# Out-projection in passes of 3, 3 and 2 token tiles, with the next unit's parts in front of the evacuation copies

## The chip, the cores and the metric

The kernel runs on one core of a Trainium2 chip. Its time is the device time of one execution in microseconds, the median of several runs. The engines of the core are TensorE (PE), VectorE (DVE), ScalarE (ACT), GpSimd (POOL) and SyncE (SP). Each works through a queue of its own in program order, and they meet only at semaphores. PSUM, into which PE accumulates, has eight banks of 128 x 512 float32.

## The reference

One layer of a hybrid encoder over 1024 tokens of width 1024: a feed-forward block (FFN), a mixer and a second FFN, each between two RMS norms and with a residual.

```python
x = x + 0.5 * rmsnorm(swiglu(rmsnorm(x, g_ffn1_pre), w1_gate, w1_up, w1_down), g_ffn1_post)
h = rmsnorm(x, g_mix_pre)
z = h @ w_in                       # pool channels, q, k, v
mix = concat(pool_mixer(z), attention_mixer(z)) @ w_out
x = x + rmsnorm(mix, g_mix_post)
x = x + 0.5 * rmsnorm(swiglu(rmsnorm(x, g_ffn2_pre), w2_gate, w2_up, w2_down), g_ffn2_post)
```

The change touches the product with `w_out` (1024 x 1024), the residual and the norm behind it, and the first steps of the second FFN. All is float32; every product is made of three matmuls of split operands (high x high, high x low, low x high).

## The kernel before

The 1024 tokens are 8 tiles of 128 rows. The out-projection (`project_out` on each engine) runs in three passes over the 8 blocks of 128 rows of `w_out`. A pass holds the token tiles of one entry of `OUT_TILES` (line 121), (0,1,2), (3,4) and (5,6,7), in PSUM: tile m of the pass in banks 2m and 2m+1, one for each half of 512 columns. A step of 8 blocks x 3 passes is a unit n, 0 to 23. Unit n of three tiles is 18 matmuls of 512 columns, one of two tiles is 12 (`out_unit`, line 2467). PE starts a unit when `lo_done` says that both its operands are split.

ACT makes the high parts, DVE the low ones: `out_hi(n)` (line 1143) and `out_lo(n)` (line 1710) split the block of `w_out` (from `raw`, into one of three slots of `ring`) and the tokens' block of `mixT` (into `mhi` and `mlo`, three slots too). While PE runs unit n, both engines make the parts of unit n+2. The high part of unit n+2 waits on `used` until PE has finished unit n-1, whose slot it takes. SP loads the blocks of `w_out` four units ahead (line 686).

At the end of a pass the tiles are copied from PSUM to `y` (`evac_mix`, lines 1147 and 1714): ACT takes the left half of each tile, DVE the right one. All but the last tile of a pass are released by `mix_fin` within the last unit, the last one by `used`. The first unit of the next pass waits at each tile for the copies that free its banks (line 2481).

Each tile then goes through these steps, in loops over n that place them by hand in the tables of lines 151 and 152, n being the unit that PE runs meanwhile:

- `OUT_SQ1`: ACT sums the squares of y (`sq1`); POOL turns them into a factor
- `OUT_Z`: DVE multiplies y by the gains (`scale_y`, line 1270)
- `OUT_NEW`: DVE makes the new residual (`x_new`, line 1278) from the loaded old one
- `OUT_SQ2`: ACT stores the new residual, loads the old one of tile i+2, and sums squares again (`sq2`, line 837); POOL makes the second factor
- `OUT_NORM`: DVE norms the tile in place (`x_norm`, line 1287); it also waits until the store of the same rows has landed
- `OUT_TURN`: before unit n PE transposes the tile into banks 6 and 7 (`turn_x`, line 2053); ACT takes the high part (`x_hi`, line 845) and copies it (`x_copy`, line 852), and DVE takes the low part behind the copy (`x_lo`, line 1297)

Tiles 0 to 3 go through all of it in the loop, tile 4 up to the second squares. `last_mixed` (lines 1179 and 1745) does the rest: the copies of the last pass, tiles 5, 6 and 7 up to their norms, and the tails of the gate and up weights (`hi_tail`, `lo_tail`; tails X and Y of ACT stand at n = 21 and 22 of the loop already). The second FFN starts with tail products on PE (`tail_product`, line 2085), the first of which needs bank 7, hence turned tile 3 split by DVE. Between them stand the transposes of tiles 4 to 7 (`turn_second`, line 2062), the first two into banks 2 and 0. The full products begin with `product(1, 0)`, called product (0,0) here, at line 2168.

## Time and profile before

| | us |
|---|---|
| median of 3 runs | 1683.01 (1682.83 to 1684.64) |
| the profiled execution | 1682.97 |
| its span | 1681.2 |
| PE busy in it | 1661.3 |
| DVE, ACT, POOL busy | 1129.4, 705.7, 637.5 |

The span runs from the first to the last instruction of the profiled execution; the 1.8 us around it belong to the time as well. In the trace a start time counts from the start of the span. Matmuls overlap in the pipeline: each is recorded with 0.39 us, but the next starts 0.23 us behind it. The out-projection lies between about 947 and 1048 us, its passes 1 and 2 between 988.5 and 1048.05 us. A row of the timeline is start, duration, engine, line, operation, tile written <- tiles read with shapes, and count; in brackets the idle time of the engine before it and what ended that.

### The profile page before, as it was taken

What the parts mean: (1) busy time and instruction counts of PE and PEld (TensorE: products, weight loads), DVE (VectorE), ACT (ScalarE), POOL (GpSimd) and SP (SyncE); (2) the same over time, 40 slices, a digit from 0 to 9 for tenths busy, and PEclk for the clock granted to TensorE, in tenths of its full rate; (3) what the DMA queues carried; (4) which work ended last, traced back from release to release, by engine and by line L of the source; (5) the groups of instructions that cost most, each with busy time, mean ns of one, the idle gap of its engine ahead of it and who ended that gap; (6) DMA issues with size and microseconds to landing.
All of it is one profiled execution on the core that took longest, in us unless ns stands there. A gap on an engine that the chain in (4) does not pass through costs nothing. (4 is left out here: it accounts for less than half of the span.)

```text
span 1681.2 us, 21483 instructions
## 1 busy us (share of the span) xinstructions
PE 1661.3 (99%) x7843; PEld 1364.1 (81%) x7843; DVE 1129.4 (67%) x1413; ACT 705.7 (42%) x1250; POOL 637.5 (38%) x485
## 2 busy tenths in 40 slices
PE   7999999999999999999999999999999999999998
PEld 6888888888877888888778788888888888888886
DVE  7866666656679695433656788986565566668878
ACT  7433333333353464432455657633333333354454
POOL 3465555444274030106301121456454445347111
PEclk9999999999999999999999999999999999999999
DMA  7142223331973364433311266224322323494362
GB/s 222 49 137 95 94 94 104 126 121 70 305 243 100 121 189 136 134 105 96 89 53 38 65 215 209 91 85 133 124 94 94 118 95 113 143 322 140 106 230 102
DMA packets 161864, 218.67 MB, mean 130 GB/s; under 512 B 13088, under 2 KB 99296, under 8 KB 161760
## 3 DMA queue, kind: packets, MB, share of 16 engines
q1 hardware_dynamic: 153856, 189.51, 35.3%
q10 hardware_dynamic: 7056, 25.10, 4.3%
q0 software_dynamic: 848, 2.69, 0.5%
q8 instruction: 63, 1.03, 0.3%
q14 instruction: 41, 0.34, 0.1%
HBM read 162.87 MB, written 52.95 MB: 128 GB/s over the span
## 5 line engine op out<-in xcount | busy, mean ns | idle before, releaser
L2168 PE MATMUL ps<-xg,ring 128*128 128x512 f32 x1120 | 436.3, 390 | 0.8 <-DVE uu L1352 0.4
L2170 PE MATMUL ps<-xg,ring 128*128 128x512 f32 x1120 | 435.8, 389 | 0.0
L2169 PE MATMUL ps<-xg,ring 128*128 128x512 f32 x1120 | 435.7, 389 | 0.0
L2168 PEld LDWEIGHTS ps<-xg,ring 128*128 128x128 f32 x1120 | 210.2, 188 | 45.4 <-DVE ring L1242 1.8
L2169 PEld LDWEIGHTS ps<-xg,ring 128*128 128x128 f32 x1120 | 210.3, 188 | 43.5
L2170 PEld LDWEIGHTS ps<-xg,ring 128*128 128x128 f32 x1120 | 210.2, 188 | 43.5
L2239 PE MATMUL ps<-ring 128*128 128x512 f32 x584 | 229.3, 393 | 0.6 <-DVE ring L1250 0.6
L2241 PE MATMUL ps<-ring 128*128 128x512 f32 x584 | 227.4, 389 | 0.0
L2240 PE MATMUL ps<-ring 128*128 128x512 f32 x584 | 227.3, 389 | 0.0
L747 ACT ACTIVATE ring<-t_sum 128x512 fp32r<-128x512 f32 x160 | 100.2, 630 | 280.1 <-PE ps L2170 158.7
L1259 DVE TENSOR_TENSOR ring<-raw,ring 128x1024 fp32r<-128x1024 f32 x64 | 82.1, 1282 | 133.9 <-ACT ring L781 133.9
L1851 POOL TENSOR_TENSOR t_sum<-raw 128x512 f32<-128x512 f32 x80 | 112.9, 1431 | 129.7 <-DVE ring L1242 114.3
L1242 DVE TENSOR_TENSOR ring<-t_sum,ring 128x512 fp32r<-128x512 f32 x160 | 151.7, 957 | 14.8 <-ACT ring L747 14.6
L1873 POOL TENSOR_TENSOR u_a<-hst 128x512 f32<-128x512 f32 x40 | 65.9, 1648 | 236.2 <-DVE hst L1377 236.2
L1818 POOL TENSOR_SCALAR ms<-ss 128x1 f32<-128x1 f32 x44 | 23.1, 526 | 316.9 <-ACT junk_d L816 109.2
L1250 DVE TENSOR_TENSOR ring<-st_op,ring 128x1024 fp32r<-128x1024 f32 x66 | 118.1, 1794 | 31.2 <-ACT ring L763 31.1
L2239 PEld LDWEIGHTS ps<-ring 128*128 128x128 f32 x584 | 109.6, 188 | 27.8 <-DVE ring L1250 4.5
L1242 DVE TENSOR_TENSOR ring<-raw,ring 128x512 fp32r<-128x512 f32 x120 | 128.0, 1066 | 4.0 <-ACT ring L747 4.0
L2241 PEld LDWEIGHTS ps<-ring 128*128 128x128 f32 x584 | 109.6, 188 | 22.9
L2280 PE MATMUL ps<-xe,ring 128*128 128x512 f32 x320 | 127.6, 399 | 0.0
L2240 PEld LDWEIGHTS ps<-ring 128*128 128x128 f32 x584 | 109.7, 188 | 22.0
L2282 PE MATMUL ps<-xe,ring 128*128 128x512 f32 x320 | 125.0, 391 | 0.0
(226 smaller groups left out, 2756.2 us busy)
## 6 DMA issues: line engine op xcount, KB each, us to landing
st_op<-hd_dram SPq DMA_DIRECT2D x148, 256.0 KB, 2.7
raw<-in_w_gate_dram SPq DMA_DIRECT2D x20, 1024.0 KB, 6.4
raw<-in_w_up_dram SPq DMA_DIRECT2D x20, 1024.0 KB, 5.4
raw<-in_w_in_dram SPq DMA_DIRECT2D x40, 512.0 KB, 3.8
hd_dram<-u_b SPq DMA_DIRECT2D x64, 256.0 KB, 6.3
hd_dram<-hst SPq DMA_DIRECT2D x48, 256.0 KB, 6.4
raw<-in_w_out_dram SPq DMA_DIRECT2D x24, 512.0 KB, 3.8
hd_dram<-u_a SPq DMA_DIRECT2D x42, 256.0 KB, 6.3
```

Source lines behind the costliest of these rows:

```text
L747: act.activation(small(m % RING, 0), src, ACT.Copy).then_inc(hi_done, 4 if m == M_FRONT - 1 else 1)
L1242: dve.tensor_tensor(small(m % RING, 1), src, small(m % RING, 0).bitcast(F32), ALU.subtract)\
L1250: a = dve.tensor_tensor(lo, src, hi.bitcast(F32), ALU.subtract)
L1851: pool.tensor_tensor(t_tile(n, t), x, y, ALU.subtract).then_inc(t_done, 1)
L2168: pe.matmul(acc, hi[:, a, :], x_hi, start=(a == 0 and not more), stop=False, skip_group_check=more)
L2169: pe.matmul(acc, hi[:, a, :], x_lo, start=False, stop=False, skip_group_check=more)
L2170: mm = pe.matmul(acc, lo[:, a, :], x_hi, start=False, stop=(a == HALF_D - 1), skip_group_check=more)
L2239: pe.matmul(acc, s_hi, w_hi, start=(j == 0 and not top), stop=False, skip_group_check=top)
L2240: pe.matmul(acc, s_hi, w_lo, start=False, stop=False, skip_group_check=top)
L2241: return pe.matmul(acc, s_lo, w_hi, start=False, stop=(j == PAIRS - 1), skip_group_check=top)
L2280: pe.matmul(ps[:, bank, :], hi[:, a, :], x_hi, start=(a == 0), stop=False)
L2282: mm = pe.matmul(ps[:, bank, :], lo[:, a, :], x_hi, start=False, stop=(a == DT - 1))
```

## The change

Pass 1 takes three tiles, (3,4,5), and pass 2 two, (6,7). A table gives the banks: pass 2 puts tile 6 in banks 2 and 3 and tile 7 in banks 0 and 1, so its first tile waits for the copies of tile 4 and its second for those of tile 3. On ACT and DVE, the parts of unit n+2 stand in front of the copies at the end of a pass instead of behind them. The tables of the norm steps have new places. In `last_mixed`, ACT takes the squares of tile 5 in front of the copies of tiles 6 and 7, and DVE begins with the scaling of tile 5. `turn_second` waits for the copies of tile 6 before it writes banks 2 and 3, and of tile 7 before banks 0 and 1. POOL's queue and SP's loads are as before.

```diff
--- before.py
+++ after.py
@@ -118,7 +118,8 @@
 RAW_SLOTS = 4
 IN_UNITS = (POOL_DIM + 3 * N_HEADS * HEAD) // P
 OUT_UNITS = DT
-OUT_TILES = [(0, 1, 2), (3, 4), (5, 6, 7)]
+OUT_TILES = [(0, 1, 2), (3, 4, 5), (6, 7)]
+OUT_BANK = [(0, 2, 4), (0, 2, 4), (2, 0)]
 
 
 def down_step(d):
@@ -148,8 +149,8 @@
 Q_FFN, Q_MIX = (0, 16), 8
 R_FFN, R_MIX = (0, 16), 8
 
-OUT_SQ1, OUT_Z, OUT_NEW, OUT_SQ2 = (7, 8, 9, 17, 18), (8, 10, 13, 17, 19), (9, 11, 15, 18, 21), (11, 13, 16, 19, 22)
-OUT_NORM, OUT_TURN = (12, 14, 17, 20), (16, 18, 20, 22)
+OUT_SQ1, OUT_Z, OUT_NEW, OUT_SQ2 = (7, 8, 9, 15, 16), (8, 9, 11, 16, 19), (9, 10, 12, 18, 20), (10, 11, 13, 19, 21)
+OUT_NORM, OUT_TURN = (11, 12, 14, 20), (13, 15, 18, 22)
 EARLY = len(OUT_SQ1)
 
 FILL, FILL_BANK = (6, 0, 8, 3, 14), (5, 5, 5, 5, 6)
@@ -1150,18 +1151,18 @@
                         act.wait_ge(mix_fin, sum(len(t) - 1 for t in OUT_TILES[:part]) + b + 1)
                     else:
                         act.wait_ge(used, OUT_U0 + OUT_UNITS * (part + 1))
-                    act.activation(y_tile(i)[:, 0:HALF], ps[:, 2 * b, :], ACT.Copy).then_inc(mix_act, 1)
+                    act.activation(y_tile(i)[:, 0:HALF], ps[:, OUT_BANK[part][b], :], ACT.Copy).then_inc(mix_act, 1)
 
             def project_out():
                 x_load(R_MIX)
                 x_load(R_MIX + 1)
                 for n in range(3 * OUT_UNITS - 1):
-                    if n % OUT_UNITS == OUT_UNITS - 1:
-                        evac_mix(n // OUT_UNITS)
                     if n + 2 == OUT_EARLY:
                         out_x_hi(n + 2)
                     elif OUT_EARLY < n + 2 < 3 * OUT_UNITS:
                         out_hi(n + 2)
+                    if n % OUT_UNITS == OUT_UNITS - 1:
+                        evac_mix(n // OUT_UNITS)
                     for i in range(HT):
                         if n == OUT_TURN[i]:
                             x_hi(Q_FFN[1] + i, 6)
@@ -1178,8 +1179,9 @@
 
             def last_mixed():
 
+                sq1(R_MIX + EARLY, junk_f[:, :], mixed)
                 evac_mix(2)
-                for i in range(EARLY, NT):
+                for i in range(EARLY + 1, NT):
                     sq1(R_MIX + i, junk_f[:, :], mixed)
                 hi_tail(1, Z_T)
                 for i in range(EARLY, NT - 1):
@@ -1717,17 +1719,17 @@
                         dve.wait_ge(mix_fin, sum(len(t) - 1 for t in OUT_TILES[:part]) + b + 1)
                     else:
                         dve.wait_ge(used, OUT_U0 + OUT_UNITS * (part + 1))
-                    dve.tensor_copy(y_tile(i)[:, HALF:D], ps[:, 2 * b + 1, :]).then_inc(mix_dve, 1)
+                    dve.tensor_copy(y_tile(i)[:, HALF:D], ps[:, OUT_BANK[part][b] + 1, :]).then_inc(mix_dve, 1)
 
             def project_out():
                 dve.wait_ge(g_in, 64)
                 for n in range(3 * OUT_UNITS - 1):
-                    if n % OUT_UNITS == OUT_UNITS - 1:
-                        evac_mix(n // OUT_UNITS)
                     if n + 2 == OUT_EARLY:
                         out_x_lo(n + 2)
                     elif OUT_EARLY < n + 2 < 3 * OUT_UNITS:
                         out_lo(n + 2)
+                    if n % OUT_UNITS == OUT_UNITS - 1:
+                        evac_mix(n // OUT_UNITS)
                     for i in range(EARLY):
                         if n == OUT_Z[i]:
                             scale_y(R_MIX + i, g_post_r)
@@ -1741,10 +1743,10 @@
                 lo_tail(1, X_T)
 
             def last_mixed():
+                scale_y(R_MIX + 5, g_post_r)
                 lo_tail(1, Y_T)
                 x_norm(Q_FFN[1] + EARLY - 1, g_pre_r)
                 evac_mix(2)
-                scale_y(R_MIX + 5, g_post_r)
                 x_new(R_MIX + 5)
                 scale_y(R_MIX + 6, g_post_r)
                 x_new(R_MIX + 6)
@@ -2072,8 +2074,8 @@
                     pe.wait_ge(xlo_done, 3 - i)
                     pe.wait_ge(xcopy_done, 3 - i)
                 else:
-                    pe.wait_ge(mix_act, 7 - i)
-                    pe.wait_ge(mix_dve, 7 - i)
+                    pe.wait_ge(mix_act, 7 + i)
+                    pe.wait_ge(mix_dve, 7 + i)
                 src = xn_tile(p, HT + i)
                 for a in range(DT):
                     mm = pe.transpose(ps[:, bank + a // 4, a % 4 * P:(a % 4 + 1) * P], src[:, a * P:(a + 1) * P],
@@ -2478,12 +2480,12 @@
                         pe.wait_ge(pT_dve, NTILES)
                     if n == 0 and (m, c) == (2, 1):
                         tr_copied(pe, TR_NAT[1])
-                    if l == 0 and part and c == 0 and m < len(OUT_TILES[part - 1]):
-                        i = OUT_TILES[part - 1][m]
+                    if l == 0 and part and c == 0:
+                        i = OUT_TILES[part - 1][OUT_BANK[part - 1].index(OUT_BANK[part][m])]
                         pe.wait_ge(mix_act, i + 1)
                         pe.wait_ge(mix_dve, i + 1)
                     hi, lo = (h[:, b, m * P:(m + 1) * P] for h in hs_out)
-                    acc, cols = ps[:, 2 * m + c, :], slice(c * HALF, (c + 1) * HALF)
+                    acc, cols = ps[:, OUT_BANK[part][m] + c, :], slice(c * HALF, (c + 1) * HALF)
                     pe.matmul(acc, hi, big(b, 0)[:, cols], start=(l == 0), stop=False)
                     pe.matmul(acc, hi, big(b, 1)[:, cols], start=False, stop=False)
                     mm = pe.matmul(acc, lo, big(b, 0)[:, cols], start=False, stop=(l == OUT_UNITS - 1))
```

## Rows read from the trace of the kernel before

**Rows 1.** The page: busy time of TensorE and others; granted clock in 40 slices.

```profile
PE 1661.3 (99%) x7843; PEld 1364.1 (81%) x7843; DVE 1129.4 (67%) x1413; ACT 705.7 (42%) x1250; POOL 637.5 (38%) x485
...
PEclk9999999999999999999999999999999999999999
```

**Rows 2.** TensorE's waits, whole span: for whom, us in total, times, longest.

```profile
PE ps L2487 <- DVE mlo L1707: 0.5, 1, 0.5
...
PE ps L2487 <- DVE y L1720: 0.4, 1, 0.4
...
PE ps L2168 <- DVE uu L1352: 0.4, 1, 0.4
```

**Rows 3.** Timeline of TensorE, at the two waits (columns as told above).

```profile
991.86 0.50 PE L2487 MATMUL ps<-ring,mhi 128*128 128x512 f32 x1 [0.51 <-DVE mlo L1707]
...
1012.52 0.47 PE L2487 MATMUL ps<-ring,mhi 128*128 128x512 f32 x1 [0.42 <-DVE y L1720]
```

**Rows 4.** Timeline of VectorE and ScalarE, in front of the first wait.

```profile
985.95 0.69 DVE L1720 COPY y<-ps 128x512 f32<-128x512 f32 x1 [0.73 <-PE ps L2489]
...
988.67 0.60 ACT L1153 ACTIVATE y<-ps 128x512 f32<-128x512 f32 x1 [0.76 <-PE ps L2489]
...
989.16 1.05 ACT L781 ACTIVATE ring<-raw 128x1024 fp32r<-128x1024 f32 x1
...
990.25 1.23 DVE L1259 TENSOR_TENSOR ring<-raw,ring 128x1024 fp32r<-128x1024 f32 x1 [0.89 <-ACT ring L781]
...
991.39 0.42 DVE L1707 TENSOR_TENSOR mlo<-mixT,mhi 128x256 fp32r<-128x256 f32 x1
```

**Rows 5.** Timeline of TensorE: last transposes, start of unit 22, first tail product.

```profile
1038.96 1.04 PE L2053 MATMUL ps<-ident,y 128*128 128x128 f32 x8
...
1039.76 0.47 PE L2487 MATMUL ps<-ring,mhi 128*128 128x512 f32 x1
...
1048.05 1.98 PE L2112 MATMUL ps<-xg,tail_w 128*128 128x512 f32 x8
```

**Rows 6.** Groups of VectorE by line, 983 to 1066 us: busy us, mean ns.

```profile
L1259 DVE TENSOR_TENSOR ring<-raw,ring 128x1024 fp32r<-128x1024 f32 x17 | 20.7, 1219 | 4.3 <-ACT ring L781 4.3
...
L1278 DVE SCALAR_TENSOR_TENSOR y<-y,r,x_buf 128x1024 f32<-128x1024 f32 x8 | 10.2, 1279 | 0.8 <-POOL r L1820 0.8
...
L1270 DVE TENSOR_TENSOR y<-y,g_post_r 128x1024 f32<-128x1024 f32 x8 | 9.8, 1220 | 1.0 <-ACT junk_f L816 1.0
...
L1287 DVE SCALAR_TENSOR_TENSOR y<-y,r,g_pre_r 128x1024 f32<-128x1024 f32 x6 | 7.7, 1281 | 0.9 <-POOL r L1820 0.9
```

**Rows 7.** Timeline of ScalarE and VectorE: splits and copies of turned tiles.

```profile
1022.43 1.07 ACT L845 ACTIVATE xg<-ps 128x512 fp32r<-128x512 f32 x2
...
1041.01 1.03 ACT L852 ACTIVATE y<-ps 128x1024 f32<-128x1024 f32 x1
...
1042.95 1.07 ACT L732 ACTIVATE tail_w<-raw 128x1024 fp32r<-128x1024 f32 x1
...
1042.14 1.29 DVE L1297 TENSOR_TENSOR xg<-ps,xg 128x512 fp32r<-128x512 f32 x2 [3.03 <-ACT y L852]
```

**Rows 8.** Timeline behind the last pass, up to product (0,0).

```profile
1051.91 1.28 DVE L1278 SCALAR_TENSOR_TENSOR y<-y,r,x_buf 128x1024 f32<-128x1024 f32 x1 [0.77 <-POOL r L1820]
...
1054.16 1.06 ACT L837 ACTIVATE junk_f<-y 128x1024 f32<-128x1024 f32 x1 [0.69 <-issue]
...
1058.36 1.28 DVE L1287 SCALAR_TENSOR_TENSOR y<-y,r,g_pre_r 128x1024 f32<-128x1024 f32 x1 [0.44 <-POOL r L1820]
...
1059.57 1.28 DVE L1278 SCALAR_TENSOR_TENSOR y<-y,r,x_buf 128x1024 f32<-128x1024 f32 x1
...
1066.46 0.50 PE L2168 MATMUL ps<-xg,ring 128*128 128x512 f32 x1
```

**Rows 9.** Transfers of residual tiles in this stretch: loads; then loads and stores together.

```profile
DMA to landing us min/median/max: 3.8/5.2/6.4
...
DMA to landing us min/median/max: 2.9/4.5/6.4
```

## Prediction

> **What bounds the kernel now.** I read four views in this order. First the busy shares: TensorE (PE) is busy for 1661.3 us of a 1681.2 us span, and its granted clock stays at the upper level, 2.4 GHz, in every slice [rows 1]. So the time is the sum of PE's matmuls plus whatever PE is made to wait. The change neither adds nor removes a matmul: 8 units of (3+3+2) tiles are as many as 8 units of (3+2+3). It can act only through PE's waits.
>
> Second, who PE waited for. In the whole out-projection two waits are listed, 0.5 us on the low part of the unit's mixed rows and 0.4 us on an evacuation copy [rows 2]. Third, where these stand in PE's order of time: at the start of the second unit of pass 1, and after the transposes that stand in front of pass 2 [rows 3]. Fourth, what ScalarE (ACT) and VectorE (DVE) did in front of the first wait: ACT started the high part of that unit at 989.16, only after the third evacuation copy, DVE followed at 990.25 and 991.39, and PE went on at 991.86 [rows 4].
>
> **What can be gained.** The reader needs PE's pace first. From 1039.76 to 1048.05 PE ran two units of 18 matmuls in 8.29 us [rows 5]. I take 0.2265 us for one and 0.13 us for the restart behind transposes or a wait. A unit of three tiles is then 4.08 us, one of two tiles 2.72 us. A recorded matmul lasts 0.39 us, so an idle gap hides 0.16 us more of lost pace. The first wait costs 0.51 + 0.16 + a restart of 0.1 = 0.77 us, the second 0.42 + 0.16 and about 0.1 at its restart = 0.68 us. Both go: with the parts of unit 9 in front of the copies, ACT can start them when unit 6 is done. That is about 984.7: DVE's first copy starts at 985.95 [rows 4], six matmuls (1.36) and 0.2 behind the start of unit 7, and ACT follows the end of a unit by 0.3. They are ready over 3 us before PE wants them. The copy moves on DVE from 985.95 to about 987.4, and PE wants its bank 4.08 behind the start of unit 7, at 988.5. At the second boundary the parts of unit 17 are ready before unit 16 starts, and the bank that unit 16 writes first is that of tile 4, copied about 0.4 us ahead. **Gain 1.45 us.** Nothing else in PE's queue in front of the last pass is late.
>
> **What the last pass has to carry.** It shrinks from eight units of 4.08 to eight of 2.72 us, but still holds the norm steps of tiles 3 and 4 and the splits of two transposed tiles. Here I walk through both queues, with T the start of unit 16. DVE's operations cost their mean less 0.08 us, since the next starts that much before the recorded end: low part of the weights 1.14, scaling 1.13, new residual 1.20, norm 1.20 [rows 6], split of a transposed tile 1.20 (1.29 recorded at 1042.14, [rows 7]), low part of a two-tile row block 0.34 (0.42 recorded, [rows 4]).
>
> ACT ends pass 1 with the copy of tile 5, from T+0.20 to T+0.69. Behind it stand the high split of turned tile 1 (0.96), its copy (0.90), the sum of squares of tile 3 (1.04), and only then the high part of unit 18, at T+3.59 [rows 7]. The split is two operations, 1.07 together, and ACT's next starts 0.1 before the recorded end; copy and square together are 1041.01 to 1042.95, 1.94, of which the copy is 0.90 (1.03 less 0.1 or so). DVE starts the low part 1.09 later (989.16 to 990.25 in [rows 4]), at T+4.68. From there DVE has no gap up to the norm of tile 3, which the change puts behind the parts of unit 22: five pairs of low parts (5 x 1.48 = 7.40), two scalings (2.26), one new residual (1.20), one split (1.20), in all 12.06. The norm starts at T+16.74, and PE can transpose its result 1.33 later, at **T+18.07**. PE itself gets there after six units (16.31), one set of transposes (0.80) and a restart (0.13), at T+17.24. **New wait 0.8 us.** In the kernel before, PE did not wait there; the units were longer.
>
> Next is the first tail product of the second feed-forward. It needs bank 7, which DVE frees with the split of turned tile 3. From the start of the norm of tile 3: new residual of tile 4 at +1.20; its store and the next load are issued when it ends, and the square starts 2.25 after it started (1051.91 to 1054.16 in [rows 8]); the square takes 1.04, the high tail part 0.95, the high split 0.96, then the copy, whose start DVE's split follows by 1.13 (1041.01 to 1042.14 in [rows 7]), and PE can start 1.34 later. That is 8.87. PE arrives there after transposes (at 1.33 and 0.80 long), a restart and 24 matmuls (5.44), 7.70. **New wait 1.2 us.** Before, this split was done 4.6 us ahead.
>
> Then the second transposes of that stage, tile 5. From DVE's split of turned tile 3 at X (PE's tail product starts at X+1.34), DVE's queue holds: the split 1.20, tail part 1.13, scaling 1.13, tail part 1.13, norm 1.20, two evacuation copies (0.60 each), new residual 1.20, scaling 1.13, new residual 1.20, tail part 1.13, scaling 1.13. These sum to 12.78; then the norm of tile 5, and PE 1.33 behind it: X+14.11. PE arrives at X+1.34 + 5.57 + 0.80 + 5.57 = X+13.3. **New wait 0.8 us**, and 1.0 if the norm waits for GpSimd's factor (before, it started 4.2 us after its square, 1054.16 to 1058.36 [rows 8]; here 2.1 to 4.2 are possible). I take 1.0.
>
> Last, the new residual of tile 7. It needs its load, issued about 0.5 us ahead of the square of tile 5. ACT reaches that square behind the copy of tile 6 (X+5.8, 0.74 until ACT sees it), the squares of tiles 6 and 7 (1.3 and 1.05), the third tail part and two DMA issues (1.3): X+10.2. So the load is issued at about X+9.7. Loads of this kind landed in 3.8, 5.2 and 6.4 us (least, median, most) [rows 9]: at X+13.5, 14.9, 16.1. DVE is free for it at about X+14.1. In the profile of before, product (0,0) starts 6.89 us after this operation (1059.57 to 1066.46 [rows 8]), which gives X+21.8 (21.0 to 23.0), or 20.5 us after the start of the tail products (19.7 to 21.7). Before, it was 1066.46 - 1048.05 = 18.41 us. **This stretch costs 2.1 us more (1.3 to 3.3)**, with the wait of 1.0 within it.
>
> **Sum.** -1.45 + 0.8 + 1.2 + 2.1 = **+2.65 us**. Behind product (0,0) the chains of all engines start from this same residual, so I carry the shift through unchanged; PE's remaining waits there are too small to absorb it (the longest is 0.4 us, [rows 2]). The profiled execution of before took 1682.97 us (span 1681.2 and 1.8 around it), 0.04 below the median of 1683.01. **Forecast 1685.6 us.**
>
> Unknown costs. The norm of tile 3 also waits for the store of the same rows: issued when its residual ends, at T+11.5, wanted at T+16.7, so 5.2 us, against 2.9, 4.5 and 6.4 for stores and loads of these rows together [rows 9]: 0 to 1.2 us, taken as 0 by the median. The parts of unit 18 are ready at T+6.3 and wanted at T+6.2, those of unit 19 at T+8.9 and T+9.1: 0 to 0.3 us in all, taken as 0. Transfers of the tail weights are issued later, but the first is out at T+10.3 and wanted at T+21; the weights of unit 23 are out at T+8.9 and wanted at T+14.9: 0 for all.
>
> [...]
>
> **Rivals.** (a) *No queue builds up and the gain stays.* It would do so if DVE reached the norm of tile 3 before T+15.9, 0.8 us sooner than the walk says, and the two-tile rest after the last pass then shortened the way to product (0,0). For it: my steps of 1.1 to 1.2 us are means of one execution, and twelve of them stand in a row, so that 0.07 us less for each would do. Against it: the walk finds no gap between unit 18's low part and that norm. It gives 1682.97 - 1.45, less at most 0.3 for the small wait in front of product (0,0): 1681.2 to 1681.5 us. Up to zero net cost I count as this case. Chance 0.18. (b) *Landings decide*, and the change is slower by over 0.2%. Place: the store of tile 3 in front of its norm, and the load of tile 7 in front of its residual. The point is a store that lands over 5.2 us after its issue; the load delays its residual from 4.4 us on, and brings the sum over 0.2% from 6.0 us on. At the longest landings, +1.2 each: 1685.6 + 2.4 = 1688.0; either one gives 1686.8. For it: both fall into a stretch with weight, tail and residual transfers side by side, and 6.4 us was seen for both. Chance 0.22. (c) *The move doesn't do what it says:* the parts of unit 9 are still late because their weights have not landed when ACT turns to them. Against it: four slots of weights are loaded ahead. The gain is then 0.7 and the time 1686.4. Chance 0.04. The forecast case, 0 to +3.4 us, has 0.56.
>
> **How the numbers follow.** A measurement of this kernel tells about 0.2%, 3.4 us, from no change: below 1679.6 is faster, above 1686.4 slower. Faster would need more than all of PE's waits in this part, so 0.01. Slower holds case (b) and half of (c): 0.23. Same: 0.76. The range reaches into (a) down to 1682.0 and into (b) up to 1687.6, and leaves out about 0.1 on either side.
>
> **What would show it.** Right: no wait of PE at the start of units 9 and 16; the last unit of the out-projection starting to close about 0.6 us sooner than before; a PE wait on y of the norm line in front of the transposes before unit 22, one on the split (or the copy) in front of the first tail product, one in front of the second transposes of that stage; DVE without a gap from unit 18's parts to the norm of tile 3. The load of tile 7 issued over 8 us after the tail products start. Wrong: DVE idle inside the last pass, or the tail products starting less than 7 us behind the last transposes of the pass.

## The result, and the profile after

The changed kernel takes 1687.01 us (median of 22 runs, 1685.72 to 1688.76), the kernel before 1683.22 (22 runs, 1682.07 to 1685.06). The ratio is 1.0022, with a 95% interval of 1.0016 to 1.0027: slower by 3.8 us, just over what a measurement of this kernel can tell from no change. It lies inside the forecast range and 1.4 us above the forecast value. The profiled execution has a span of 1684.8 us, 3.6 more than before, and PE is as busy as it was (1661.5 us), at full granted clock in every slice: the loss is all waits.

These are TensorE's waits in the changed kernel between 980 and 1125 us (engine, line, tile, what it waited for; us in total, times, longest). They answer [rows 2].

```profile
PE ps L2081 <- DVE y L1289: 1.7, 1, 1.7
PE ps L2055 <- DVE y L1289: 1.4, 1, 1.4
PE ps L2114 <- DVE xg L1299: 1.2, 1, 1.2
PE ps L2170 <- DVE ring L1244: 0.5, 2, 0.3
```

Both waits of [rows 2] in the out-projection are gone, and three others stand in their place. TensorE's timeline says where: transposes before units 18 and 22, first tail product, transposes of tiles 4 and 5, product (0,0). It answers [rows 3, 5, 8].

```profile
1028.34 1.04 PE L2055 MATMUL ps<-ident,y 128*128 128x128 f32 x8
...
1041.76 1.09 PE L2055 MATMUL ps<-ident,y 128*128 128x128 f32 x8 [1.36 <-DVE y L1289]
...
1049.50 2.06 PE L2114 MATMUL ps<-xg,tail_w 128*128 128x512 f32 x8 [1.18 <-DVE xg L1299]
...
1055.03 1.03 PE L2081 MATMUL ps<-ident,y 128*128 128x128 f32 x8
...
1063.20 1.10 PE L2081 MATMUL ps<-ident,y 128*128 128x128 f32 x8 [1.67 <-DVE y L1289]
...
1069.96 0.50 PE L2170 MATMUL ps<-xg,ring 128*128 128x512 f32 x1 [0.20 <-DVE ring L1244]
```

VectorE in the last pass has no gap from unit 18's low part (1027.60) to the end of unit 22's (1039.71), and then one of 0.7 us, ended by GpSimd's factor. It answers [rows 6, 7].

```profile
1027.60 1.23 DVE L1261 TENSOR_TENSOR ring<-raw,ring 128x1024 fp32r<-128x1024 f32 x1 [0.62 <-ACT ring L782]
...
1037.02 1.22 DVE L1272 TENSOR_TENSOR y<-y,g_post_r 128x1024 f32<-128x1024 f32 x1
1038.15 1.22 DVE L1261 TENSOR_TENSOR ring<-raw,ring 128x1024 fp32r<-128x1024 f32 x1
1039.29 0.42 DVE L1709 TENSOR_TENSOR mlo<-mixT,mhi 128x256 fp32r<-128x256 f32 x1
1040.42 1.28 DVE L1289 SCALAR_TENSOR_TENSOR y<-y,r,g_pre_r 128x1024 f32<-128x1024 f32 x1 [0.71 <-POOL r L1822]
...
1047.95 1.29 DVE L1299 TENSOR_TENSOR xg<-ps,xg 128x512 fp32r<-128x512 f32 x2 [3.58 <-ACT y L853]
...
1061.86 1.28 DVE L1289 SCALAR_TENSOR_TENSOR y<-y,r,g_pre_r 128x1024 f32<-128x1024 f32 x1 [0.44 <-POOL r L1822]
1063.06 1.28 DVE L1280 SCALAR_TENSOR_TENSOR y<-y,r,x_buf 128x1024 f32<-128x1024 f32 x1
```

**One distance for all runs.** The attention part, which is the same in all these kernels, ends up to 1.8 us sooner or later from one execution to the next, so start times of different kernels can't be set beside each other. What can is a distance inside one trace. I take it from the last pair of coefficient matmuls in pass 0 (before unit 6) to product (0,0). In the kernel before that is 979.86 to 1066.46, 86.60 us; in the changed one 979.79 to 1069.96, 90.17. The difference, 3.57 us, is the whole of the span's 3.6. There is one profiled execution of each kernel, and two of the kernels norm3_first and reordered; these two pairs differ by 0.54 and 0.04 us in this distance.

### The profile page after: what moved, and what is told of

It reads as the page before. It is cut to its first block and busy times, and to the rows that moved or that the text cites. A ratio compares the mean times of both kernels' runs of the same rounds, so it can differ in the third digit from the quotient of the medians.

```text
span 1684.8 us, 21484 instructions
## 1 busy us (share of the span) xinstructions
PE 1661.5 (99%) x7843; PEld 1363.3 (81%) x7843; DVE 1130.5 (67%) x1413; ACT 705.7 (42%) x1250; POOL 636.6 (38%) x485
```

## The experiments

The table gives the distance just described, the difference to the kernel before, and the timed ratio, each to runs of the kernel before on the same chip. Its median was 1683.4 beside parts_only, copies_first, norm3_first and new3_early; 1683.69 beside norm3_again, turn3_first, three_moves and reordered; 1683.55 beside tile5_first, reordered_again and reordered_2.

| kernel | distance, us | to before | median, us | ratio to before (95%) |
|---|---|---|---|---|
| before | 86.60 | | 1683.22 | |
| changed | 90.17 | +3.57 | 1687.01 | 1.0022 (1.0016 to 1.0027) |
| parts_only | 86.95 | +0.35 | 1683.24 | 1.0000 (0.9990 to 1.0009) |
| copies_first | 91.42 | +4.82 | 1687.74 | 1.0027 (1.0017 to 1.0037) |
| norm3_first | 90.90 | +4.30 | 1687.96 | 1.0026 (1.0014 to 1.0037) |
| norm3_again | 91.44 | +4.84 | 1687.33 (one) | |
| new3_early | 90.14 | +3.54 | 1687.13 | 1.0021 (1.0012 to 1.0030) |
| turn3_first | 88.80 | +2.20 | 1685.24 | 1.0009 (1.0000 to 1.0018) |
| three_moves | 87.56 | +0.96 | 1684.53 | 1.0006 (0.9997 to 1.0015) |
| tile5_first | 88.93 | +2.33 | 1686.46 | 1.0016 (1.0007 to 1.0025) |
| reordered | 85.70 | -0.90 | 1682.34 | 0.9990 (0.9981 to 0.9999) |
| reordered_again | 85.74 | -0.86 | 1681.82 | 0.9991 (0.9982 to 1.0000) |
| reordered_2 | 85.62 | -0.98 | 1684.82 | 1.0003 (0.9994 to 1.0012) |

### The order of parts and copies alone

In the kernel before, on ScalarE and, alike, on VectorE:

```diff
-                    if n % OUT_UNITS == OUT_UNITS - 1:
-                        evac_mix(n // OUT_UNITS)
                     if n + 2 == OUT_EARLY:
                         out_x_hi(n + 2)
                     elif OUT_EARLY < n + 2 < 3 * OUT_UNITS:
                         out_hi(n + 2)
+                    if n % OUT_UNITS == OUT_UNITS - 1:
+                        evac_mix(n // OUT_UNITS)
```

> The kernel before with one part of the change alone: the parts of unit n+2 in front of the copies; tiles (0,1,2), (3,4), (5,6,7) and all tables as before. Theory 1 (parts late behind the copies cost PE 0.77 us at unit 9, and the order alone is only good where VectorE has room): no wait of PE at unit 9, but at the start of unit 16 the copy of tile 3 on VectorE now stands behind the parts of unit 17 (1.14 + 0.47 us), so that PE waits about 1.6 us longer there than the 0.4 us of before. Together about +0.8 us. Rival (the order of parts and copies brings the whole gain by itself): both waits gone, -1.4 us.

No wait at unit 9, and at the start of pass 2 one of 1.60 us in place of the 0.42 of [rows 3]. TensorE's timeline of this kernel:

```profile
1013.16 0.47 PE L2487 MATMUL ps<-ring,mhi 128*128 128x512 f32 x1 [1.60 <-DVE y L1720]
```

So at the end of a two-tile pass VectorE has no room, and what is put in front of its copies comes off PE's time at the pass boundary: -0.77 and +1.18, near the measured +0.35 of distance. Theory 1 held in direction, at less than half of its +0.8; the order alone brings nothing.

### The copies first again

In the changed kernel, the same swap backwards.

```diff
+                    if n % OUT_UNITS == OUT_UNITS - 1:
+                        evac_mix(n // OUT_UNITS)
                     if n + 2 == OUT_EARLY:
                         out_x_hi(n + 2)
                     elif OUT_EARLY < n + 2 < 3 * OUT_UNITS:
                         out_hi(n + 2)
-                    if n % OUT_UNITS == OUT_UNITS - 1:
-                        evac_mix(n // OUT_UNITS)
```

> The changed kernel with the copies put back in front of the parts; tiles 3, 3, 2 and tables as changed. Theory 1 (VectorE's queue in the last pass is fixed to the end of pass 1, not to PE): PE waits 0.5 us (idle) at unit 9 and about 0.6 us at unit 17 again, 1.5 us together, but the wait in front of the transposes before unit 22 shrinks by the 0.7 us of the second, so the time is +0.8 us against the changed kernel. Rival (each wait adds to the end): +1.5 us.

Its timeline of TensorE around the last pass:

```profile
1026.06 0.50 PE L2489 MATMUL ps<-ring,mhi 128*128 128x512 f32 x1 [0.51 <-DVE mlo L1709]
...
1028.93 1.04 PE L2055 MATMUL ps<-ident,y 128*128 128x128 f32 x8
...
1030.23 0.50 PE L2489 MATMUL ps<-ring,mhi 128*128 128x512 f32 x1 [0.27 <-DVE mlo L1709]
...
1042.78 1.09 PE L2055 MATMUL ps<-ident,y 128*128 128x128 f32 x8 [1.37 <-DVE y L1289]
```

Both theories missed. Unit 9 has no wait here, although its parts stand behind the copies: unit 8 now has three tiles, 4.08 us instead of 2.72, and that alone covers them, as the order alone did in parts_only. The order of parts and copies pays at unit 17 (0.51 of idle time) and at unit 18 (0.27), in front of the two-tile pass. And the wait before unit 22 did not shrink (1.37 against 1.36): ScalarE's parts of unit 17 now stand behind its copies too, so its queue, and VectorE's behind it, moved back with PE. +1.25 us against the changed kernel, where +0.8 and +1.5 were expected.

### The norm of tile 3 in front of the parts of unit 22

```diff
+                    if n == OUT_NORM[3]:
+                        x_norm(Q_FFN[1] + 3, g_pre_r)
                     if n + 2 == OUT_EARLY:
                         out_x_lo(n + 2)
...
-                        if i < HT and n == OUT_NORM[i]:
+                        if i < HT - 1 and n == OUT_NORM[i]:
                             x_norm(Q_FFN[1] + i, g_pre_r)
```

> The changed kernel with one step moved: VectorE norms tile 3 in front of the parts of unit 22 instead of behind them. Theory 1 (VectorE's queue alone sets the wait of 1.4 us in front of the transposes before unit 22): the norm starts at about 1038.2, the wait is gone, -1.5 us at the first tail product or, as far as the parts of unit 22 follow later, -1.4. Theory 2 (GpSimd's factor for that norm, whose first operation took 3.1 us in the changed kernel while VectorE had two-input operations back to back, sets it as well): the norm starts where the factor is ready. If VectorE's waiting leaves GpSimd free, that is about 1039, a wait of PE of 0.1 us at the transposes and 0.5 us at unit 22; -0.8 us. If not, 1040.4 as before, and PE waits longer, for the parts of unit 22 now stand behind the norm: +0.6 us.

VectorE's timeline of this kernel:

```profile
1036.85 1.22 DVE L1272 TENSOR_TENSOR y<-y,g_post_r 128x1024 f32<-128x1024 f32 x1
1039.57 1.28 DVE L1289 SCALAR_TENSOR_TENSOR y<-y,r,g_pre_r 128x1024 f32<-128x1024 f32 x1 [1.49 <-DMA xs_dram<-y]
```

And the store among its DMA issues of 1034 to 1036 us (KB, us from issue to landing):

```profile
xs_dram<-y ACTq DMA_DIRECT2D x1, 512.0 KB, 5.2
```

Queue alone would have let the norm start at 1038.0. The factor would have too, near enough: it was there at 1038.8. What ended the gap of 1.49 us is the store of tile 3, issued at 1034.30 and landed 5.2 us later. PE's wait before unit 22 fell from 1.36 to 0.67 us, but the parts of unit 22 and the residual of tile 4 now stood behind a norm that waited; PE lost 0.38 us at unit 22 and 1.96 in front of the tail products, and the distance grew by 0.7 us (by 1.3 in a second execution, norm3_again). So three things are due at nearly the same moment: queue, factor and store. Theory 1 fell, theory 2 had the direction for the wrong cause.

### Residual and squares of tile 3 one unit earlier

```diff
-(9, 10, 12, 18, 20), (10, 11, 13, 19, 21)
+(9, 10, 12, 17, 20), (10, 11, 13, 18, 21)
```

> The changed kernel with new residual and second squares of tile 3 one unit earlier (units 17 and 18 instead of 18 and 19), so that the factor for its norm has some 2 us more. Theory 1 (queue alone): nothing gained, the norm starts behind the parts of unit 22 as before, PE waits 1.4 us. Theory 2 (the factor adds 0.7 us to the queue's 0.8): the norm starts at 1039.6 to 1039.8, and PE's idle time in front of the transposes falls from 1.36 to about 0.7 us; -0.6 us in all.

Idle time before unit 22 fell to 0.78 us, as theory 2 said, and the norm followed unit 22's parts without a gap. In the end nothing was gained: PE's transposes before unit 22 came only 0.28 us nearer to those before unit 18 (13.14 against 13.42), since ScalarE's squares now stood in front of unit 21's high part, and the wait in front of the transposes of tile 5 grew from 1.7 to 1.9. What this run does show is why the factor was late. GpSimd's first operation for tile 3 in the changed kernel, in norm3_first and in new3_early, one fence for each:

```profile
1036.64 3.12 POOL L1820 TENSOR_SCALAR ms<-ss 128x1 f32<-128x1 f32 x1 [5.93 <-ACT junk_f L838]
```

```profile
1036.47 1.65 POOL L1822 TENSOR_SCALAR ms<-ss 128x1 f32<-128x1 f32 x1 [5.93 <-ACT junk_f L838]
```

```profile
1036.28 0.19 POOL L1820 TENSOR_SCALAR ms<-ss 128x1 f32<-128x1 f32 x1 [4.47 <-ACT junk_f L838]
```

It is one operation on one column, the first of the two that make the factor. In the changed kernel it ends at 1039.76, 0.05 us after VectorE's row of two-input operations does (1039.29 + 0.42 above). In norm3_first it ends at 1038.12, 0.05 us after the last of them before VectorE's gap (1036.85 + 1.22). In new3_early VectorE was then in the split of turned tile 2, whose one input is in PSUM, and it took 0.19 us. VectorE's timeline of new3_early:

```profile
1035.45 1.28 DVE L1299 TENSOR_TENSOR xg<-ps,xg 128x512 fp32r<-128x512 f32 x2
```

The Trainium skill, "SBUF — State Buffer", Who interferes with whom, says that a VectorE instruction with two inputs in SBUF shuts out a GpSimd instruction that reads SBUF, and that whichever comes first holds the ports. The three rows agree. The first two add that GpSimd can stay shut out over several such instructions in a row, and not only over one. But it is not always so. GpSimd's first operation for tile 6 in the changed kernel:

```profile
1055.76 0.52 POOL L1820 TENSOR_SCALAR ms<-ss 128x1 f32<-128x1 f32 x1 [3.84 <-ACT junk_f L817]
```

It ended at 1056.28, 0.05 us after one VectorE instruction of this kind (1054.96 + 1.27), while the next, the scaling at 1056.15, was already running. What decides whether it gets in between two of them, no run here shows.

### Turned tile 3 first on ScalarE

```diff
-                        if n == OUT_TURN[i]:
+                        if n == (*OUT_TURN[:3], OUT_TURN[3] - 1)[i]:
```

> The changed kernel with one step moved on ScalarE: the high split and the copy of turned tile 3 stand in front of the store and the squares of tile 4 and of the first tail part, not behind them. Theory 1 (the second wait, 1.2 us in front of the first tail product, is ScalarE's order): that wait is gone and the tail products start 1.3 us sooner behind the last transposes; the third wait (1.7 us, in front of the transposes of tile 5) stays as it is, since VectorE's queue starts as much sooner; in all -1.3 us against the changed kernel. Rival (the third wait hangs on GpSimd's factors and the squares of tiles 6 and 7, which do not move): the third wait grows by what the second loses, nothing gained.

TensorE's timeline of this kernel, from the transposes before unit 22 to those of tile 5:

```profile
1042.20 1.09 PE L2055 MATMUL ps<-ident,y 128*128 128x128 f32 x8 [1.36 <-DVE y L1289]
...
1048.60 1.98 PE L2114 MATMUL ps<-xg,tail_w 128*128 128x512 f32 x8
...
1062.25 1.09 PE L2081 MATMUL ps<-ident,y 128*128 128x128 f32 x8 [1.72 <-DVE y L1289]
```

The second wait is gone, the other two are as they were, and the distance is 1.37 us shorter. That wait was ScalarE's order and nothing else. Theory 1 held to 0.1 us.

### The three moves together

> The changed kernel with three moves: residual and squares of tile 3 one unit earlier, its norm in front of the parts of unit 22, turned tile 3 in front of the squares of tile 4 on ScalarE. Theory 1 (queue order): first and second wait gone, but for up to 0.5 us at unit 22, the third about as before; product (0,0) 2.3 us sooner than in the changed kernel relative to the start of unit 16, time about 1685. Rival (store of tile 3 in front of its norm: it landed 5.2 us after its issue in the run with the norm moved): the norm starts no sooner than 15.3 us after the start of unit 16, so that PE waits 0 to 0.3 us at the transposes and 0.4 us at unit 22.

No wait is listed before unit 22 or in front of the tail products (transposes at 1028.65 and 1040.90, tail at 1047.38 us); the third is left, 1.62 us. The distance is 2.61 us shorter than in the changed kernel, of which 1.37 is the move on ScalarE. On top of it, the two moves of tile 3, of which one brought nothing and one lost by itself, bring 1.2 us. With the residual one unit earlier the norm, at 1038.99, waits for nothing: the factor was there at 1036.30, and the store, issued at 1033.30, had landed in 4.8 us. Not shown is what the pair brings without the move on ScalarE, or the norm's move with that move alone: in norm3_first the loss stood in front of the tail products, which is the wait that the move on ScalarE takes away.

### The third wait: tile 5 first

On top of the three moves:

```diff
                 sq1(R_MIX + EARLY, junk_f[:, :], mixed)
                 evac_mix(2)
+                x_store(R_MIX + EARLY)
+                x_load(R_MIX + EARLY + 2)
+                sq2(Q_FFN[1] + EARLY, junk_f[:, :])
                 for i in range(EARLY + 1, NT):
...
                 scale_y(R_MIX + 5, g_post_r)
+                x_new(R_MIX + 5)
                 lo_tail(1, Y_T)
                 x_norm(Q_FFN[1] + EARLY - 1, g_pre_r)
                 evac_mix(2)
-                x_new(R_MIX + 5)
```

> The kernel with the three moves, and tile 5's steps in front of those of tiles 6 and 7: its residual straight behind its scaling on VectorE, its store, load and squares straight behind the copies on ScalarE, both its factors ahead of the others on GpSimd. The place of its norm in VectorE's queue stays. Theory 1 (the third wait is VectorE's queue and, on top, about 1.1 us for GpSimd's factor, which stands behind those of tiles 6 and 7): the norm no longer waits for the factor, the wait in front of the transposes of tile 5 falls from 1.6 to about 0.5 us and product (0,0) comes 1.1 us sooner. Rival (the load of tile 7 sets product (0,0)): the wait falls, but product (0,0) moves by less than 0.3 us against the kernel with three moves, unless the load is issued as much sooner. As the load is issued some 5 us sooner here, the trace has to tell: the load must have landed well ahead of the residual of tile 7.

On GpSimd, both factors of tile 5 stand in front of those of tiles 6 and 7. VectorE's timeline of this kernel, from the scaling of tile 5 to its norm:

```profile
1047.62 1.23 DVE L1275 TENSOR_TENSOR y<-y,g_post_r 128x1024 f32<-128x1024 f32 x1 [0.76 <-ACT junk_f L817]
1049.62 1.28 DVE L1283 SCALAR_TENSOR_TENSOR y<-y,r,x_buf 128x1024 f32<-128x1024 f32 x1 [0.77 <-POOL r L1827]
...
1053.15 1.28 DVE L1725 COPY y<-ps 128x512 f32<-128x512 f32 x2
1055.10 1.23 DVE L1275 TENSOR_TENSOR y<-y,g_post_r 128x1024 f32<-128x1024 f32 x1 [0.67 <-ACT junk_f L817]
1057.10 1.29 DVE L1283 SCALAR_TENSOR_TENSOR y<-y,r,x_buf 128x1024 f32<-128x1024 f32 x1 [0.77 <-POOL r L1827]
...
1060.57 1.28 DVE L1292 SCALAR_TENSOR_TENSOR y<-y,r,g_pre_r 128x1024 f32<-128x1024 f32 x1
```

The norm no longer waits for its factor, as expected, and yet the wait in front of tile 5's transposes is still 1.38 us (1.62 without this change, 0.5 expected), and the distance is 1.4 us longer. Nothing lies between a tile's own steps any more, so VectorE waits for squares and factors three times more (0.77, 0.67, 0.77), and the copy of tile 6 comes so late that PE also waits 1.43 us in front of the transposes of tile 4. Theory 1 was right on what the norm waited for and wrong on what its removal is worth, with all else that this edit moves. The rival is out: the load of tile 7 was issued at 1051.36, its residual ran at 1061.77. In the changed kernel itself that load was issued at 1056.68 and landed in 5.4 us, at 1062.1, while VectorE reached the residual at 1063.06.

### A new order that beats both

Passes, banks and the order of parts and copies as changed; from unit 16 on both queues are written out. ScalarE takes the squares of tile 5 inside the last pass and turned tile 3 ahead of the squares of tile 4. GpSimd follows the order of the squares. VectorE's queue from unit 16 on, as written in the new kernel:

```python
                out_lo(18)
                scale_y(R_MIX + 3, g_post_r)
                out_lo(19)
                x_new(R_MIX + 3)
                out_lo(20)
                out_lo(21)
                x_lo(Q_FFN[1] + 2, 6, copied=True)
                scale_y(R_MIX + 4, g_post_r)
                x_norm(Q_FFN[1] + 3, g_pre_r)
                out_lo(22)
                x_new(R_MIX + 4)
                out_lo(23)
                scale_y(R_MIX + 5, g_post_r)
                x_lo(Q_FFN[1] + 3, 6, copied=True)
                lo_tail(1, X_T)
...
                evac_mix(2)
                x_new(R_MIX + 5)
                x_norm(Q_FFN[1] + 4, g_pre_r)
                lo_tail(1, Y_T)
                scale_y(R_MIX + 6, g_post_r)
                x_new(R_MIX + 6)
                scale_y(R_MIX + 7, g_post_r)
                x_new(R_MIX + 7)
                x_norm(Q_FFN[1] + 5, g_pre_r)
                lo_tail(1, Z_T)
                x_norm(Q_FFN[1] + 6, g_pre_r)
                x_norm(Q_FFN[1] + 7, g_pre_r)
```

> Passes of 3, 3 and 2 and parts in front of copies as in the changed kernel, with the steps of tiles 3 to 7 in a new order on all three engines from unit 16 on, worked out from the two queues: squares of tile 5 and its scaling inside the last pass, parts of unit 21 in front of the split of turned tile 2, norm of tile 3 in front of the parts of unit 22, residuals of tiles 5 to 7 ahead of the norms of tiles 5 and 6. Theory 1 (all that the change loses is order): no wait of PE over 0.4 us between unit 9 and product (0,0), which starts 41.9 us after unit 16 (47.0 in the changed kernel); 1.6 us below the kernel before, 1681.6. Rival (VectorE's work does not fit into the shorter last pass, whatever the order): at least 1.5 us of waits remain in some place and the time is not below the kernel before.

TensorE's timeline of this kernel (transposes before units 18 and 22, tail, transposes of tiles 4 and 5, product (0,0), transposes of tile 6, product (1,0), which is `product(1, 1)` in the code):

```profile
1029.15 1.04 PE L2082 MATMUL ps<-ident,y 128*128 128x128 f32 x8
...
1041.04 1.04 PE L2082 MATMUL ps<-ident,y 128*128 128x128 f32 x8
...
1047.82 2.06 PE L2141 MATMUL ps<-xg,tail_w 128*128 128x512 f32 x8 [0.26 <-ACT tail_w L733]
...
1053.35 1.04 PE L2108 MATMUL ps<-ident,y 128*128 128x128 f32 x8
...
1059.71 1.03 PE L2108 MATMUL ps<-ident,y 128*128 128x128 f32 x8
...
1066.30 0.39 PE L2197 MATMUL ps<-xg,ring 128*128 128x512 f32 x1
...
1069.03 1.03 PE L2108 MATMUL ps<-ident,xn 128*128 128x128 f32 x8
...
1070.52 0.49 PE L2197 MATMUL ps<-xg,ring 128*128 128x512 f32 x1 [0.45 <-DVE ring L1261]
```

One wait of 0.26 us is listed up to product (0,0), which starts 42.6 us after unit 16 (41.9 expected, 47.1 in the changed kernel, both by the transposes before unit 18 less 5.44). The same work on VectorE fits into the shorter pass, so the rival is out: what the change lost was order. The ratio is 0.9990; the same kernel beside other runs gave it again:

> The reordered kernel once more, beside the others of this call, since its gain of 0.1% is near what a measurement can tell. If the gain is real, 1.0 to 1.7 us below the kernel before again; if it was chance, within 0.5 us of it.

0.9991 (0.9982 to 1.0000), 1.7 us below the kernel before beside it. The interval of the first run just clears 1, that of the second touches it; with the distance of 85.70 and 85.74 against 86.60 I take a gain of about 1 to 1.7 us as real. It is of the size of the smallest difference that these intervals can tell.

### The load of the up weights

In the reordered kernel PE waits 0.45 us at product (1,0) (0.29 in the kernel before), and ScalarE waited 5.85 us for the up weights just ahead of it. Their load is held back until the third tail is split. The edit splits it two steps sooner and, besides, puts the low part of product (0,0) in front of the norm of tile 7, instead of behind it in `first_steps`.

```diff
                 scale_y(R_MIX + 7, g_post_r)
+                lo_tail(1, Z_T)
+                x_norm(Q_FFN[1] + 5, g_pre_r)
                 x_new(R_MIX + 7)
-                x_norm(Q_FFN[1] + 5, g_pre_r)
-                lo_tail(1, Z_T)
                 x_norm(Q_FFN[1] + 6, g_pre_r)
+                lo_g(1, 0)
                 x_norm(Q_FFN[1] + 7, g_pre_r)
```

> The reordered kernel with three steps of VectorE moved again: the low part of the third tail two steps earlier, so that the up weights are loaded about 2.3 us sooner (ScalarE waited 5.9 us for them and PE 0.45 us at product (1,0)), and the low part of product (0,0) in front of the norm of tile 7. If the load is what PE waits for there: the wait of 0.45 us in front of product (1,0) is gone or halved and the time is 0.5 us below the reordered kernel. If it is not: same time, or up to 0.5 us more, since the norms of tiles 5 and 7 come later.

ScalarE's wait for the load fell to 2.5 us, but PE waits more. TensorE's timeline of this kernel, at the transposes of tile 6 and product (1,0):

```profile
1071.01 1.07 PE L2110 MATMUL ps<-ident,xn 128*128 128x128 f32 x8 [1.42 <-DVE y L1333]
...
1072.71 0.50 PE L2199 MATMUL ps<-xg,ring 128*128 128x512 f32 x1 [0.64 <-DVE ring L1261]
```

VectorE stood idle for 2.17 us in front of the part of product (0,0) and started it at 1064.50; the norm of tile 7, whose factor was there at 1063.68, and the splits stood behind it and came late. The distance of 85.62 ends at product (0,0) and doesn't hold this loss. The median is 1684.82, 3.0 us above the reordered kernel beside it (1681.82).

This run moves two things at once and can't say whether the load matters. The two executions of the reordered kernel can. ScalarE's first split of up weights in reordered, and then in reordered_again:

```profile
1069.11 1.15 ACT L748 ACTIVATE ring<-raw 128x512 fp32r<-128x512 f32 x2 [5.85 <-DMA raw<-in_w_up_dram]
```

```profile
1066.35 1.15 ACT L748 ACTIVATE ring<-raw 128x512 fp32r<-128x512 f32 x2 [4.19 <-DMA raw<-in_w_up_dram]
```

The same load of 1 MB landed 8.3 us after its issue in the first and 6.5 us in the second. In the first PE went from product (0,0) to product (1,0) in 4.22 us, in the second in 3.52 without a wait. So the landing of this load is worth up to 0.7 us here.

### The clock behind a wait

> The same kernel as the one with the norm of tile 3 moved, looked at once more, for PE's clock: in the first look its granted clock fell to 0.50 behind a wait of 1.96 us in front of the tail products, and 16 matmuls there took 1.7 us longer. If the fall belongs to this pattern of waits, it is there again. If it is an accident of one execution, the clock stays at 1.00 and the 16 matmuls take 3.6 us.

The windows of norm3_first (us of the stretch; busy us and count of each engine; then granted clock, DMA share, GB/s):

```profile
1045.00:1050.00 5.00, 3.15 (x14) 2.25 (x13) 1.43 (x3) 5.00 (x8) 0.74 (x2) 1.00 0.70 244
1050.00:1052.00 2.00, 1.89 (x7) 1.55 (x8) 2.00 (x2) 1.42 (x4) 1.38 (x2) 0.77 0.00 1
1052.00:1054.00 2.00, 2.00 (x6) 1.63 (x5) 2.00 (x3) 0.00 (x0) 0.53 (x1) 0.50 0.00 0
1054.00:1056.00 2.00, 2.00 (x9) 1.59 (x9) 2.00 (x4) 0.86 (x1) 0.00 (x0) 0.87 0.66 171
```

And of norm3_again:

```profile
1050.00:1052.00 2.00, 1.97 (x9) 1.66 (x10) 2.00 (x3) 1.33 (x4) 1.47 (x2) 1.00 0.00 0
1052.00:1054.00 2.00, 2.00 (x11) 1.65 (x10) 2.00 (x3) 0.00 (x0) 0.45 (x1) 1.00 0.00 0
```

The same kernel, the same waits (1.96 and 2.05 us idle in front of the tail products): in one execution the clock fell to 1.2 GHz and 16 matmuls took 5.3 us, in the other it stayed at 2.4 GHz and they took 3.7. No cost shows in the distance, which is 90.90 us with the fall and 91.44 without it: the slower stretch took the place of the third wait, which is 1.94 us in the second execution and none in the first.

## Why the prediction was right, and where it was off

The forecast was +2.65 us, by its steps; the distance says +3.57. That is in the stated range, and beyond the 0 to +3.4 us of the forecast case.

| step of the sum | forecast | measured |
|---|---|---|
| waits at units 9 and 16 go | -1.45 | -1.35 |
| wait before unit 22 | +0.8 | +1.55 |
| wait in front of the tail products | +1.2 | +1.32 |
| tail products to product (0,0) | +2.1 (20.5 against 18.41) | +2.05 (20.46) |

The measured values come from the rows above. From the coefficient matmuls to unit 16 (1028.34 - 5.44 = 1022.90) are 43.11 us; before it was 32.66, to which eight more tiles of six matmuls (10.87) and one more set of transposes with its restart (0.93) add up to 44.46. The transposes before unit 22 came at 1041.76, and PE could have been there about 11.87 us after 1028.34, at 1040.21 (in the reordered kernel, without a wait, 1029.15 to 1041.04 are 11.89). The tail started at 1049.50; 1041.76 + 0.85 + 5.57 is 1048.18.

**The gain** had the right size and half a wrong cause. The sum put the share of unit 9 down to the order of parts and copies. Parts_only and copies_first show that either the order or the longer unit 8 takes that wait away by itself; in the changed kernel the order pays at units 17 and 18, for which the forecast had no term.

**The wait before unit 22** was the mis-sized term: 0.8 for 1.55. The walk through VectorE's queue was right to 0.1 us: it put the end of unit 22's parts at T+16.7, and with T = 1022.90 they ended at 1039.7, T+16.8. What it left out is that GpSimd's factor could be later than VectorE. It asked only whether the store would be. The store landed 5.2 us after its issue, just at the bound of 5.2 that the prediction gave; the factor came 0.7 us after it. The trace of before had a sign of this. GpSimd's small operations lasted 0.19 to 2.94 us in its out-projection, and one factor took 4.84 us by itself:

```profile
1000.21 1.82 POOL L1818 TENSOR_SCALAR ms<-ss 128x1 f32<-128x1 f32 x1 [3.10 <-ACT junk_f L837]
1002.11 2.94 POOL L1820 TENSOR_TENSOR r<-ms,neg_half 128x1 f32<-128x1 f32 x1
```

The prediction priced the factor of tile 5 (2.1 to 4.2 us from square to norm) but not that of tile 3. With 5.0 us (1035.40 to 1040.42) it was beyond both.

**The wait in front of the tail products** came as worked out, and turn3_first took it away by the one move that the walk points to.

**The last stretch** came out at 20.46 for 20.5, but not for the reason given, so this agreement is luck. The forecast had the residual of tile 7 wait for its load, at X+14.9. In the trace the load was there at X+14.1, and the residual ran at X+15.1, because VectorE had waited twice for factors, 0.49 us in front of the residual of tile 6 and 0.44 in front of the norm of tile 5 (X+13.9 for X+12.8). Queue, factor and load are within a microsecond of each other there. And the residual of tile 7 hardly sets the end of the stretch: from the transposes of tile 5 to product (0,0) PE took 6.76 us (1063.20 to 1069.96) with 0.20 idle, and 6.59 in the reordered kernel (1059.71 to 1066.30) with no wait listed. What made the stretch longer is the wait in front of these transposes, which was 1.67 us where the sum had 1.0 us. In tile5_first two such waits, 1.43 and 1.38 us, stood in this stretch.

**The rivals.** (a) fell: the queue formed. (b), landings that decide, was out by a little in the changed kernel, and true as soon as the norm was moved forward (norm3_first). (c) fell: no wait at unit 9. The chance of slower by over 0.2% was 0.23 in the forecast; the measured 0.22% (0.16 to 0.27) ends there, by the factor that no case had named.

**The signs.** The waits stand where the forecast put them, and none at units 9 and 16. Three signs of "right" missed: the last pass was to close 0.6 us sooner and closed 0.2 us later (the tail products could have started 68.39 us after the coefficient matmuls, against 68.19); the load of tile 7 was issued 7.2 us after the tail products began, not over 8; and VectorE had its gap of 0.71 us just in front of the norm of tile 3. VectorE idle inside the last pass was also named as a sign of "wrong", and it is the part that was wrong: the factor.

Not settled: how much each of the three waits is worth in time by itself, since they follow one another; and how large the reordered kernel's gain is exactly: 0.9 us by the distance both times, 1.35 and 1.7 us by the medians beside it (1682.34 against 1683.69, 1681.82 against 1683.55). The distance leaves out what follows product (0,0). To the first product that waits for `uu`, about 49 us later, the two executions are 0.5 and 1.7 us shorter than the kernel before (135.38 and 134.17 against 135.90 us), and the first was the slowest, the second the fastest of the runs timed for it. Nor was it tried whether a new order of the steps would gain as much with passes of 3, 2 and 3.

## What to carry to other kernels

When the pass that bounds the engine is made shorter, the helpers' queues must be laid out again for it: the same steps on the same engines cost 3.6 us in one order and gained 0.9 in another (by the distance). Walk each queue with durations from the trace, and at every wait write down all that must be ready there, also the small operation on a third engine and the store that has to land; where two are due at the same moment, a move of one shows only the next. Moves that bring nothing or lose by themselves can gain once another wait is out of the way.

## What the runs showed of the hardware

A GpSimd operation on one column lasted 0.19, 1.65 or 3.12 us, by whether VectorE had back-to-back instructions with two inputs in SBUF beside it (the cause was read from the rows, not tried by itself; 0.52 us beside such instructions was seen too). The granted clock of TensorE can fall to 0.50 behind a wait of 2 us or not, in the same kernel: 5.3 against 3.7 us for 16 matmuls. A 512 KB store of a residual tile landed in 2.9 us beside little other traffic and in 5.2 where tail weights and the next residual were in flight. A 1 MB load of the same weights landed in 8.3 and 6.5 us in two executions of one kernel.
